# Logits of A and memory heads as 64x64 products for four heads at once, with new steps and orders around them

### What does this kernel compute?

```python
def memory_attention(q, mem, g_mem, w_mk, w_mv, g_q, g_k):
...
    q = rms_norm(q.reshape(B, S, M_HEADS, HEAD_DIM), g_q)
    m = rms_norm(mem, g_mem)
    k = rms_norm((m @ w_mk).reshape(B, N, M_HEADS, HEAD_DIM), g_k)
    v = (m @ w_mv).reshape(B, N, M_HEADS, HEAD_DIM)
    s = jnp.einsum('bqhd,bkhd->bhqk', q, k).astype(jnp.float32) * (HEAD_DIM ** -0.5)
    p = jax.nn.softmax(s, axis=-1).astype(v.dtype)
    return jnp.einsum('bhqk,bkhd->bqhd', p, v)

def reference(x, mem, g_in, w_in, ...):
...
        h = rms_norm(x, g_in[l])
        u = h @ w_in[l]
        (q_a, k_a, v_a, q_idx, k_idx, w_idx, z_a,
         c_q, c_kv, k_rope, z_b, q_m, z_m) = jnp.split(u, offsets, axis=-1)
        y_a = dsa_attention(q_a, k_a, v_a, q_idx, k_idx, w_idx, g_qa[l], g_ka[l], pos, topk)
        y_b = mla_attention(c_q, c_kv, k_rope, w_uq[l], g_cq[l], w_ukv[l], g_ckv[l],
                            g_qb[l], g_kb[l], pos)
        y_m = memory_attention(q_m, mem, g_mem[l], w_mk[l], w_mv[l], g_qm[l], g_km[l])
        y = jnp.concatenate([
            y_a.reshape(B, S, A_WIDTH) * jax.nn.silu(z_a),
            y_b.reshape(B, S, B_WIDTH) * jax.nn.silu(z_b),
            y_m.reshape(B, S, M_WIDTH) * jax.nn.silu(z_m),
        ], axis=-1)
        x = x + y @ w_out[l]
```

### What does the change do?

Logits: `ka_pairs` and `km_pairs` hold the keys with heads 0 and 2 (and 1 and 3) side by side, the query tile has no zero halves, and one step `S` now does two units: four products of 64 by 64 in the four quarters of the array, into both logit banks. A's third pair is two products in opposite quarters. Projections: the product with the low part of a weight is a step of its own (part + 10), and the two output pieces are separate steps. The first loads are x.0, row.0, mask.0 and x.1, and all five lists are in a new order. A few small tiles move to other places.

```diff
-    OUT: [[("out", 0), ("out", 1)]],
+    OUT: [[("out", 0)], [("out", 1)]],
...
+LOWER = 10
...
-        row.0 x.0 row.1 row.2 x.1 ka.1 own.0 ka.2 x.2 ka.3 row.3 x.3 keys_own.0 row.4 row.5 x.4 keys_own.1 ka.4
...
+        x.0 row.0 mask.0 x.1 row.1 ka.1 row.2 row.3 x.2 own.0 ka.2 x.3 row.4 row.5 ka.3 x_own.0 ka.4 keys_own.0 x.4
...
-        p.8.2 p.8.1 p.0.0 p.1.0 p.9.2 p.9.1 p.10.1 p.10.2 p.11.1 p.11.2 p.2.0 p.8.0 p.9.0 p.10.0 p.3.0 p.12.1 p.4.0
...
-        PV.6 PV.7 p.44.0 y.2 p.45.0 p.46.0 p.47.0
...
+        p.8.2 p.0.0 p.8.1 p.8.11 p.8.12 p.9.1 p.9.2 p.0.10 p.1.0 p.9.12 p.10.2 p.2.0 p.10.1 p.9.11 p.10.11 p.10.12
...
+        T.7 p.43.0 PV.6 p.44.0 PV.7 p.45.0 p.43.1 y.2 p.44.1 p.46.0 p.47.0 p.45.1 p.46.1 p.47.1
...
-                    copy(qamT[LOW, 0::2, LOW], bank[LOW, :, 0, :])
-                    copy(qamT[HIGH, 0::2, HIGH], bank[LOW, :, 1, :])
-                    copy(qamT[LOW, 1::2, LOW], bank[HIGH, 0:2, 0, :])
-                    copy(qamT[HIGH, 1::2, HIGH], bank[HIGH, 0:2, 1, :]).then_inc(free(event), 1)
+                    copy(qamT[:, 0, :], bank[:, 0, :, :].rearrange("p h n -> p (h n)"))
+                    copy(qamT[LOW, 1, LOW], bank[LOW, 1, 0, :])
+                    copy(qamT[HIGH, 1, HIGH], bank[LOW, 1, 1, :])
+                    copy(qamT[LOW, 2, :], bank[HIGH, 1, :, :].rearrange("p h n -> p (h n)"))
+                    copy(qamT[HIGH, 2, :], bank[LOW, 2, :, :].rearrange("p h n -> p (h n)")).then_inc(free(event), 1)
...
-                    for t in range(NT):
-                        k = ka[:, t, ROPE + HD:].rearrange("p (h d) -> p h d", h=AH)
-                        r = ka_root[:, AH * t:AH * t + AH].unsqueeze(2).broadcast_to([P, AH, HD])
-                        ins = nc.vector.tensor_tensor(k, k, r, ALU.mult)
+                    dve.wait_ge(x_acc_ready, 1)
+                    wait_copied(dve, ("x_sum", 0))
+                    r = ka_root[:, :].rearrange("p (t h) -> p t h", t=NT).unsqueeze(3)
+                    for n in range(2):
+
+                        ins = nc.vector.tensor_tensor(
+                            ka_pairs[:, :, 0:4 * HD].rearrange("p t (j n d) -> p t n j d", n=2, d=HD)[:, :, n, :, :],
+                            ka[:, :, ROPE + HD:ROPE + 5 * HD].rearrange("p t (n j d) -> p t n j d", n=2, d=HD)[:, :, n, :, :],
+                            r[:, :, 2 * n:2 * n + 2, :].broadcast_to([P, NT, 2, HD]), ALU.mult)
+                    ins = nc.vector.tensor_tensor(
+                        ka_pairs[:, :, 4 * HD:].rearrange("p t (h d) -> p t h d", d=HD),
+                        ka[:, :, ROPE + 5 * HD:].rearrange("p t (h d) -> p t h d", d=HD),
...
-                def with_keys(key, t_hi, t_lo, t, cols):
-                    if k == 0:
-                        wait_free(pe, key)
-                    bank = psum[uses[key][0]][:, 0:cols.stop - cols.start]
-                    pe.wait_ge(hi_ready, hi_count[c])
-                    nc.tensor.matmul(bank, t_hi[:, k, tile(t)], hi[:, cols], start=(k == 0), stop=False)
-                    nc.tensor.matmul(bank, t_lo[:, k, tile(t)], hi[:, cols], start=False, stop=False)
+                def with_keys(t_hi, t_lo, lo_ready, cols):
+                    banks = [psum[uses[key][0]][:, 0:cols.stop - cols.start] for key in keys]
+                    if not low:
+                        for key, bank in zip(keys, banks):
+                            if k == 0:
+                                wait_free(pe, key)
+                            pe.wait_ge(hi_ready, hi_count[c])
+                            nc.tensor.matmul(bank, t_hi[:, k, tile(key[1])], hi[:, cols], start=(k == 0), stop=False)
+                        pe.wait_ge(lo_ready, k + 1)
+                        for key, bank in zip(keys, banks):
+                            ins = nc.tensor.matmul(bank, t_lo[:, k, tile(key[1])], hi[:, cols], start=False, stop=False)
+                        return ins
                     wait_lo(pe, c)
-                    return closes(key, nc.tensor.matmul(bank, t_hi[:, k, tile(t)], lo[:, cols], start=False, stop=(k == KC - 1)))
+                    for key, bank in zip(keys, banks):
+                        ins = closes(key, nc.tensor.matmul(bank, t_hi[:, k, tile(key[1])], lo[:, cols], start=False, stop=(k == KC - 1)))
+                    return ins
 
                 def with_all_keys(key, bank, cols):
-                    if k == 0:
-                        wait_free(pe, key)
-                    pe.wait_ge(hi_ready, hi_count[c])
-                    pe.wait_ge(xT_hi_ready, k + 1)
-                    nc.tensor.matmul(bank, hi[:, cols], hT_hi[:, k, :], start=(k == 0), stop=False)
+                    if not low:
+                        if k == 0:
+                            wait_free(pe, key)
+                        pe.wait_ge(hi_ready, hi_count[c])
+                        pe.wait_ge(xT_hi_ready, k + 1)
+                        nc.tensor.matmul(bank, hi[:, cols], hT_hi[:, k, :], start=(k == 0), stop=False)
+                        pe.wait_ge(xT_lo_ready, k + 1)
+                        return nc.tensor.matmul(bank, hi[:, cols], hT_lo[:, k, :], start=False, stop=False)
                     wait_lo(pe, c)
-                    nc.tensor.matmul(bank, lo[:, cols], hT_hi[:, k, :], start=False, stop=False)
-                    pe.wait_ge(xT_lo_ready, k + 1)
-                    return closes(key, nc.tensor.matmul(bank, hi[:, cols], hT_lo[:, k, :], start=False, stop=(k == KC - 1)))
+                    return closes(key, nc.tensor.matmul(bank, lo[:, cols], hT_hi[:, k, :], start=False, stop=(k == KC - 1)))
...
-                    for key, (first, last) in zip(keys, OUT_PIECES):
-                        ins = with_own(key, yT[:, OUT_ORDER[k], :], own[:, first:last], own[:, DM // 2 + first:DM // 2 + last], last - first)
-                if last_part[c] == (c if r else k, part) and k < KC - 1:
+                    first, last = OUT_PIECES[part]
...
-                    if branch == "A":
-                        if j == 0:
-                            wait_copied(pe, ("q_T", 0))
-                            for n in range(AP_):
-                                wait_copied(pe, ("ka_T", n))
-                        ins = nc.tensor.matmul(bank[:, :], qamT[:, j, :], kaT[:, j, :], start=True, stop=True)
-                    if branch == "M":
-                        if j == 0:
-                            wait_copied(pe, ("km_T", 0))
-                        ins = nc.tensor.matmul(bank[:, 0:NMEM], qamT[:, AP_ + j, :], kmT[:, j, :], start=True, stop=True)
+                    if branch == "A" and j == 0:
+                        wait_copied(pe, ("q_T", 0))
+                        for n in range(AP_):
+                            wait_copied(pe, ("ka_T", n))
+                    if branch == "M" and j == 0:
+                        wait_copied(pe, ("km_T", 0))
+                    if branch == "A" and j == AP_ - 1:
+                        for rows in (LOW, HIGH):
+                            ins = nc.tensor.matmul(bank[rows, :], qamT[rows, 1, rows], kaT[rows, j, :], start=True, stop=True,
+                                                   tile_position=(rows.start, rows.start))
+                    elif branch != "B":
+
+                        next_bank = wait_free(pe, ("S", u + 1))
+                        q, kT = (qamT[:, 0, :], kaT) if branch == "A" else (qamT[:, 2, :], kmT)
+                        for d_rows, dst in ((LOW, bank), (HIGH, next_bank)):
+                            for n, rows in ((0, LOW), (1, HIGH)):
+                                ins = nc.tensor.matmul(dst[rows, 0:KEYS[branch]], q[d_rows, rows], kT[d_rows, n, :], start=True, stop=True,
+                                                       tile_position=(d_rows.start, rows.start))
+                            if d_rows == LOW:
+                                ins.then_inc(filled(event), 1)
+                        event = ("S", u + 1)
```

More of the change, by code:

```diff
@@ L94 @@
-        weights.31 weights.40 weights.41 weights.42 weights.43 weights.44 weights.45 weights.46 weights.47
+        x.0 row.0 mask.0 x.1 row.1 ka.1 row.2 row.3 x.2 own.0 ka.2 x.3 row.4 row.5 ka.3 x_own.0 ka.4 keys_own.0 x.4
+        x.5 row.6 keys_own.1 ka.5 row.7 keys_own.2 ka.6 x.6 keys_own.3 x.7 ka.7 keys_own.4 tab.0 keys_own.5 keys_own.6
+        keys_own.7 u_split.0 weights.16 weights.17 gain_rows.0 weights.18 inadm.0 weights.19 weights.20 weights.21
+        weights.22 weights.32 u_split.1 weights.23 weights.24 weights.25 mem.0 weights.33 weights.34 weights.35
@@ L100 @@
-        weights.37 q_sum.0 weights.38 weights.39 distances.0 mem_sum.0 distances.1 distances.2 km_sums.0
+        weights.8 weights.9 weights.10 weights.11 weights.12 weights.13 weights.14 x_sum.0 own_sum.0 weights.15
+        weights.16 weights.17 c_sum.0 ka_sums.0 cq_sum.0 k_sums.0 weights.19 weights.20 k_sums.1 weights.21 weights.22
+        k_sums.2 k_sums.3 weights.32 clear.0 weights.23 weights.33 b_q_sum.0 weights.34 q_sum.0 weights.35 weights.36
```

(76 more changed lines are left out.)

20 lines of the change are left out of this document (7 added, 13 removed).

### What does the profiler show before the change?

One profiled execution on the slowest core, in us unless ns is written; L12 is line 12 of the kernel. 1 busy time (PEld: TensorE's weight loads), 2 busy tenths in 40 slices (PEclk: granted clock), 3 DMA queues, 4 the chain that ended last, 5 costly groups with the idle time before them and its releaser, 6 DMA issues.

```text
span 126.4 us, 2183 instructions; the slowest of 8 cores (124.7 to 126.4 us)
## 1 busy us (share of the span) xinstructions
PE 119.2 (94%) x721; PEld 84.7 (67%) x721; DVE 76.3 (60%) x166; ACT 74.0 (59%) x148; POOL 59.5 (47%) x70
## 2 busy tenths in 40 slices
PE   5957999999999999999999999999999999999980
PEld 2416888478946959785898899984375366675650
DVE  1022497079100586878799989992999965735310
ACT  4063743596026993556369876990889289764300
POOL 0025570260862377924989988160488291410000
PEclk9999999999999999999999999999999999999998
DMA  4599999999999993591656049059889999800002
GB/s 70 150 283 295 305 295 283 268 361 296 299 326 327 348 286 133 167 388 37 179 171 230 5 69 340 8 166 286 310 277 270 311 340 356 270 4 0 5 0 83
DMA packets 11262, 27.18 MB, mean 215 GB/s; under 512 B 1393, under 2 KB 3825, under 8 KB 11121
## 3 DMA queue, kind: packets, MB, share of 16 engines
q1 hardware_dynamic: 10802, 26.69, 67.4%
q10 hardware_dynamic: 448, 0.34, 1.1%
HBM read 26.76 MB, written 0.26 MB: 214 GB/s over the span
## 4 chain that ended last, share of the span: by engine, by line
PE 87%; DMA 5%; DVE 2%; ACT 1%; POOL 1%; issue 1%; SPq 0%; DVEq 0%; POOLq 0%; ACTq 0%
PE bank L1133 19%; PE bank L1142 13%; PE bank L1145 13%; PE bank L1143 13%; PE bank L1109 9%; DMA xT_raw<-in_xT 5%; PE bank L1357 3%; PE bank L1322 2%; PE bank L1329 2%; PE bank L1152 2%; PE bank L1156 1%; PE bank L1154 1%; PE bank L1227 1%; POOL w_lo L600 1%; PE bank L1229 1%; PE bank L1228 1%
## 5 line engine op out<-in xcount | busy, mean ns | idle before, releaser
L600 POOL TENSOR_TENSOR w_lo<-w_raw,w_hi 128x608 fp32r<-128x608 f32 (+2 forms) x23 | 30.1, 1321 | 36.5 <-ACT w_hi L663 36.3
L1142 PE MATMUL bank<-w_hi,hT_hi 128*128 128x480 f32 (+1 forms) x64 | 24.3, 380 | 1.3 <-DVE hT_lo L866 1.3
L1145 PE MATMUL bank<-w_lo,hT_hi 128*128 128x480 f32 (+1 forms) x64 | 23.1, 361 | 0.7 <-POOL w_lo L600 0.7
L1143 PE MATMUL bank<-w_hi,hT_lo 128*128 128x480 f32 (+1 forms) x64 | 22.9, 358 | 0.0
L663 ACT ACTIVATE w_hi<-w_raw 128x608 fp32r<-128x608 f32 (+2 forms) x24 | 14.7, 620 | 9.9 <-PE bank L1133 8.7
L866 DVE SCALAR_TENSOR_TENSOR hT_lo<-xT_raw,gain,hT_hi 128x512 fp32r<-128x512 f32 x8 | 8.3, 1042 | 15.7 <-ACT hT_hi L663 15.7
L1142 PEld LDWEIGHTS bank<-w_hi,hT_hi 128*128 128x128 f32 x64 | 12.0, 188 | 3.7 <-DVE hT_lo L866 2.2
L1145 PEld LDWEIGHTS bank<-w_lo,hT_hi 128*128 128x128 f32 x64 | 12.0, 188 | 2.3 <-POOL w_lo L600 1.4
L1143 PEld LDWEIGHTS bank<-w_hi,hT_lo 128*128 128x128 f32 x64 | 12.1, 188 | 1.2 <-issue 0.2
L1004 DVE MAX8 top<-score 128x8 f32<-128x512 f32 x16 | 11.0, 689 | 0.2
L1133 PE MATMUL bank<-w_raw,own_raw 128*64 128x392 f32 (+1 forms) x64 | 10.9, 472 | 0.0
(11 more groups left out here) (207 smaller groups left out, 242.1 us busy)
## 6 DMA issues: line engine op xcount, KB each, us to landing
w_raw<-in_w SPq DMA_DIRECT2D x16, 512.0 KB, 10.0
w_raw<-in_w SPq DMA_DIRECT2D x8, 388.0 KB, 11.3
xT_raw<-in_xT SPq DMA_DIRECT2D x8, 256.0 KB, 8.9
w_raw<-in_w SPq DMA_DIRECT2D x8, 256.0 KB, 4.2
w_raw<-in_w SPq DMA_DIRECT2D x7, 192.0 KB, 9.5
memT_raw<-in_memT SPq DMA_DIRECT2D x1, 1024.0 KB, 6.5
home_uq<-in_w SPq DMA_DIRECT2D x2, 512.0 KB, 4.4
home_kidx<-in_w SPq DMA_DIRECT2D x2, 512.0 KB, 5.0
```

The lines of the kernel that those rows point to most:

```text
L600: nc.gpsimd.tensor_tensor(lo_of(c), raw_of(c), hi_of(c).bitcast(F32), ALU.subtract).then_inc(lo_pool_ready, 1)
L1142: nc.tensor.matmul(bank, t_hi[:, k, tile(t)], hi[:, cols], start=(k == 0), stop=False)
L1143: nc.tensor.matmul(bank, t_lo[:, k, tile(t)], hi[:, cols], start=False, stop=False)
L1145: return closes(key, nc.tensor.matmul(bank, t_hi[:, k, tile(t)], lo[:, cols], start=False, stop=(k == KC - 1)))
```

### What were the times without the change?

| What | Value |
|---|---|
| median of 3 runs | 129.92 us (128.24 to 130.22) |
| profiled execution, its own time | 128.22 us |
| span of its slowest core | 126.4 us |
| TensorE (PE) busy | 119.2 us, 94% |
| TensorE weight loads (PEld) busy | 84.7 us, 67% |
| VectorE (DVE) busy | 76.3 us, 60% |
| ScalarE (ACT) busy | 74.0 us, 59% |
| GpSimd (POOL) busy | 59.5 us, 47% |
| TensorE's share of the chain that ended last | 87% |
| granted clock of that core | 0.997 |
| HBM read | 26.76 MB, 214 GB/s over the span |

### Faster or slower?

Slower: a run takes 12.5% more time than it did.

The changed kernel took 144.94 us (144.67 to 145.24, 4 runs) against 129.18 us (128.24 to 130.22, 4 runs) for the kernel before. The ratio is 1.1249, with a 95% interval of 1.1052 to 1.1446. A ratio given with an interval leaves out a kernel's slowest executions, so it can differ a little from the ratio of two medians. The spans of the single cores say more than the median here.

The account below looks back on a forecast made before the run. The prediction took TensorE to bound the kernel; 1.0 (start) + 1.4 (logits) + 0.3 (end) - 0.4 (new waits) = 2.3 us off 129.9 us gave 127.6 us, range 125.8 to 130.0.

Parts of the forecast that it names:

- The step that failed is the first: TensorE bounds the kernel, almost without a gap from 10.26 to near 123 us; its dense work's start, length and tail set the time.
- worst case: TensorE's row tiles do not overlap, the earlier start only meets the loads sooner, new orders open gaps of about 1 us: 130.9 us.
- the 2.3 us of the sum: Whole kernel: 1.0 for the start, 1.4 for logits, 0.3 for the end, less 0.4 us for new waits.
- The start: TensorE's first products: high products fill the 0.74 us wait for GpSimd's low part, x.0 comes earlier; 1.0 us gained.
- The logits: Four 64x64 tiles at once: A's three pairs from about 2.7 to 1.8 us, M's two from 1.04 to about 0.5; 1.4 us.
- The output halves: Kernel's end: the first output half finishes earlier, so its add overlaps instead of following the last product; 0.3 us gained.
- The losses of the new orders: Orders elsewhere move work without removing it; 0.4 us taken off the gain for waits that they open.

### Why was the prediction wrong?

The main cause of the measured outcome is the clock. On four of eight cores of every execution TensorE's granted clock fell. In the profiled one it went from 1.00 to 0.81 near 12 us and stayed there, a mean of 0.83, and the mean is 0.83 on the four cores of the others too. Those cores took 142.7 us on average where the four others took 125.0 us. The kernel is bound by TensorE nearly everywhere, so this goes straight into the time. Some rows of it, from the chain of the changed kernel's core 7 and then of its core 0 for the same lines (start, duration, engine, output, line):

```profile
32.31 0.26 PE bank L1184
32.57 0.49 PE bank L1166 x2
...
115.54 1.22 PE bank L1369 x8
```

```profile
30.34 0.23 PE bank L1184
30.57 0.44 PE bank L1166 x2
...
101.22 1.02 PE bank L1369 x8
```

The first product costs 0.26 for 0.23 us, 13% more, and the 64x64 products of two pairs 1.22 for 1.02 us, 20% more. Full speed over 0.81 would be 23% more, and these rows stay below it. Over all the loss is 17.7 of about 113 us, or 16%.

The step that failed is the first: that the time follows from when TensorE's dense work starts and how long it is, with its length read at the clock of the kernel before. The prediction filled TensorE's pauses, started it earlier, and took the price of each product from rows at 1.00. Nothing in it allowed for the price itself to change. Its worst case, 130.9 us, had only lost overlap and new waits in it.

The TensorE page of the Trainium skill, "TensorE: Matmul & The Clock Gate", describes in the section "Seeing it yourself" a peak-current limiter that takes a die to 13/16 of the clock within some 5 to 20 us of a third core starting dense products, and says that all-zero operands do not trip it. The level agrees (13/16 is 0.8125, the trace has 0.81), and so roughly does the time, at and just under its lower end: the clock fell 4.1 to 5.9 us after the core's first real product on all sixteen cores at the low clock in the profiled executions of four kernels. No run here had zeros in all operands of its real products; the warm-up, which has nothing else, ran at 1.00. Two things differ. The kernel before ran eight dense cores at 1.00 for over 110 us. And what fell were pairs of neighbouring cores, one to three of the four pairs, not always a set of four. For this kernel the measurement decides: dense work on all cores does not have to cost the clock.

What in the change makes it fall is settled in part:
- Not the 64x64 products. Without them the clock fell in four of four executions, 145.79 us, and in the changed kernel it had fallen over 100 us ahead of them.
- Not the first loads. With them put back it fell in six of six executions, 145.48 us. Alone in the kernel before they took 127.06 us, with none of four down.
- Not the missing pause before the first product alone. With 1.4 to 2.7 us of it put in, four of five executions fell, though on fewer pairs of cores (6 of 20).
- What TensorE does around the start of the real work decides, and not the long dense run behind it. With three more zero products in the warm-up and everything else as changed, none of four executions fell, 129.54 us, on the chip where the changed kernel with the old loads fell six times of six.
- The order of TensorE's first steps very likely has a part. With the low parts of the weights back in their old places up to chunk 12, three of ten executions fell, where four of four did with the new order (and the old logits) on the same chip. That the order alone makes the difference is not shown.

Which of these sets off the fall stays open. So is whether the data of the first products (the same instructions with zeros in place of x's low part never fell in ten executions) or their schedule counts, and whether their order is enough without the other engines' new lists (alone it did not fall in four). Both runs were made on a chip on which no kernel fell.

The smaller terms can be judged at full clock. The run with zeros for x's low part has all of the change's work and took 127.53 against 128.52 us, a ratio of 0.9951: the change is worth 0.6 us there (0.2 to 1.1), not the 2.3 us of the sum.
- The start, foreseen as 1.0 us. The first real product moved from 7.2 to 8.8 us (eight cores, mean 8.1) to 6.6 to 7.6 us (mean 7.2), and the pauses of 0.5 to 0.7 us behind it, on seven cores, are gone. The kernel before with only the new first loads and first products measures this term: 126.61 against 128.52 us, a ratio of 0.9899, which is 1.3 us (0.3 to 2.3).
- The logits, foreseen as 1.4 us. A's three pairs went from 0.86 + 0.86 + 1.00 to 1.02 + 1.00 us, M's from 1.04 to 0.67 us, together 1.1 us. Four 64x64 products do run at once, as the page "TensorEngine Tiling (Array Packing)" of the Trainium skill says under "Key Properties"; the trace agrees, with 1.02 us for two pairs. The third pair gained nothing.
- The output halves, foreseen as 0.3 us: one addition of 0.4 us less at the end.
- The losses of the new orders, foreseen as 0.4 us, were the term of the sum that was sized wrong. At full clock the cores of the kernel with only the new start average 124.5 us, and with all of the change 125.1 us, on the same chip. Logits and end should have brought 1.5 us from there, so some 2.2 us were lost. A single core says the same. Core 0 starts its real products at 7.60 us before and at 7.56 us after, both without pauses. It should then have gained 1.5 us from logits and end, but its span went from 124.7 to 125.4 us. So again some 2.2 us were lost between. The lists show part of it: the steps in which TensorE works as two or four tiles stood in 14 blocks and stand in 19. Entering and leaving a block costs time, as the chain of the changed kernel's core 0 shows:

```profile
88.28 0.86 PE bank L1155 x4
89.14 0.43 PE bank L1166
89.57 0.23 PE bank L1169
89.80 0.23 PE bank L1166
...
99.75 1.01 PE bank L1155 x4
```

The first full product behind a block takes 0.43 instead of 0.23 us, and four records of products with the core's own weights take 1.01 us at the head of a block and 0.86 us inside one. Five more blocks at 0.35 us are about 1.7 of the 2.2 us. This is an estimate from those rows and was not tried in a run. The page "TensorEngine Tiling (Array Packing)" of the Trainium skill states under "Key Properties" that a change of the tiling mode drains TensorE. The rows agree, with 0.20 us on leaving a block and 0.15 us on entering one.

### What carries over to other kernels?

Price a change of a dense kernel at the clock that the changed kernel is granted, and look at the clock of every core first: a change that starts the dense work earlier and without pauses can cost more than the pauses were worth. If some cores show a lower clock from one moment on, look at the microseconds before that moment, not at the costliest work; here the changed kernel took 129.5 us with three more zero products in the warm-up, and 145 us without. Whether the clock falls varies by execution and perhaps by chip, so count executions and cores, and run the kernel that falls again on the chip of every comparison; here the changed kernel itself was not run on the chips of the experiments, and part of the cause stays open. And when steps are cut finer, count the switches between full-array and tiled products that the new order makes.

### What did the runs show of the hardware?

- The granted clock fell to 0.81 on pairs of neighbouring cores (0 and 1, 2 and 3, 4 and 5, 6 and 7), always both together, on one to three pairs in an execution where it fell, and in the changed kernel it stayed down to the end, for 130 us.
- It does not come back although the load varies: in the changed kernel core 7 had 0.81 in every later stretch looked at, through a pause of 0.8 us.
- In the profiled executions it fell 4.1 to 5.9 us after the first real product or not at all, although the work stays dense for another 110 us. The kernel before held 1.00 on all eight cores through all of it, and none of its 34 executions in the three groups fell.
- 1.4 to 2.7 us of idle TensorE between warm-up and real products did not prevent it (it fell in 4 of 5 executions), three more zero products did (0 of 4).
- Four 64x64 products of 512 columns took 1.02 us in the four quarters of the array, and two in opposite quarters 1.00 us.
- Between full-array products, a block of tiled ones costs about 0.15 us at its head and 0.20 us behind it.
